# A mixture kernel's tile turn and side sums: banks of H in turns, earlier loads, a split copy of Y, five more rows on VectorE

**Profile.** One profiled execution on the slowest core, in us unless ns is written; L12 is line 12 of the kernel. 1 busy time (PEld: TensorE's weight loads), 2 busy tenths in 40 slices (PEclk: granted clock), 3 DMA queues, 4 the chain that ended last, 5 costly groups with the idle time before them and its releaser, 6 DMA issues.

```text
span 3330.8 us, 28895 instructions
## 1 busy us (share of the span) xinstructions
PE 2780.1 (83%) x7042; PEld 1212.1 (36%) x7042; DVE 2277.0 (68%) x5066; ACT 1355.4 (41%) x3752; POOL 1233.0 (37%) x1341
## 2 busy tenths in 40 slices
PE   7999787798779777977797779788978797879877
PEld 3445742343234223423342334233423342334311
DVE  2222448468777877787778767876788778777854
ACT  1211124643544354435443544364436443453333
POOL 0000014236334533453345334533453345333532
PEclk9999799999889998998899999988999999989999
DMA  6214339899999999999999999999999999999998
GB/s 211 90 66 171 129 138 400 298 400 413 418 421 388 421 420 420 389 417 415 419 395 416 417 420 393 418 418 413 390 421 418 414 391 421 413 409 395 406 420 369
DMA packets 185773, 1215.97 MB, mean 365 GB/s; under 512 B 22232, under 2 KB 22616, under 8 KB 46216
## 3 DMA queue, kind: packets, MB, share of 16 engines
q0 software_dynamic: 156672, 1140.92, 84.0%
q1 hardware_dynamic: 27904, 69.11, 5.8%
q10 hardware_dynamic: 1040, 4.19, 0.3%
HBM read 1200.28 MB, written 14.04 MB: 365 GB/s over the span
## 4 chain that ended last, share of the span: by engine, by line
PE 47%; DMA 27%; DVE 15%; ACT 5%; issue 4%; POOL 3%; DVEq 0%; SPq 0%; ACTq 0%; POOLq 0%
PE Y L912 23%; DMA big<-in_wuv,idx 16%; DMA slot<-in_wuv,idx 7%; PE S L864 7%; DVE big L1547 4%; PE S L840 4%; PE Y L660 3%; PE S L660 3%; DMA sam<-in_wuv,idx 3%; DVE slot L1547 2%; DVE work L1562 2%; POOL big L598 1%; DMA qpw<-qp_dram 1%; DVE sam L1547 1%; PE S L730 1%
## 5 line engine op out<-in xcount | busy, mean ns | idle before, releaser
L912 PE MATMUL Y<-big,diag 128*128 128x512 f32 (+1 forms) x2168 | 1082.8, 627 | 238.9 <-ACT diag L1101 232.3
L598 POOL DMA_INDIRECT big<-in_wuv,idx x622 | 604.4, 972 | 1107.9 <-PE Y L912 636.5
L1547 DVE CUSTOM_DVE_ANT_0 big<-S,big 128x1024 f32<-128x1024 f32 x622 | 759.9, 1224 | 342.2 <-DMA big<-in_wuv,idx 317.1
L1080 ACT ACTIVATE gel<-dots 128x1 f32<-128x1 f32 x1088 | 219.1, 201 | 1352.0 <-DVE dots L1547 1338.0
L912 PEld LDWEIGHTS Y<-big,diag 128*128 128x128 f32 (+1 forms) x2168 | 392.1, 192 | 837.5 <-issue 827.0
L912 PE MATMUL Y<-slot,diag 128*128 128x512 f32 (+1 forms) x1084 | 550.7, 632 | 127.7 <-ACT diag L1101 124.1
L1547 DVE CUSTOM_DVE_ANT_0 slot<-S,slot 128x1024 f32<-128x1024 f32 x311 | 380.7, 1224 | 159.4 <-DMA slot<-in_wuv,idx 146.4
L598 POOL DMA_INDIRECT slot<-in_wuv,idx x311 | 304.2, 978 | 474.4 <-PE Y L912 330.6
L1101 ACT ACTIVATE diag<-ident,amp 128x128 f32<-128x128 f32 x884 | 354.9, 401 | 29.0
L912 PEld LDWEIGHTS Y<-slot,diag 128*128 128x128 f32 (+1 forms) x1084 | 197.8, 194 | 429.2 <-issue 421.1
L912 PE MATMUL Y<-sam,diag 128*128 128x512 f32 (+1 forms) x540 | 272.0, 628 | 55.1 <-ACT diag L1101 53.6
(11 more groups left out here) (195 smaller groups left out, 2432.7 us busy)
## 6 DMA issues: line engine op xcount, KB each, us to landing
big<-in_wuv,idx POOLq DMA_INDIRECT x622, 10.0
big<-in_w_in SPq DMA_DIRECT2D x8, 1024.0 KB, 11.4
big<-in_wqT SPq DMA_DIRECT2D x4, 2048.0 KB, 8.0
slot<-in_wuv,idx POOLq DMA_INDIRECT x311, 10.0
big<-in_xT SPq DMA_DIRECT2D x9, 512.0 KB, 3.7
big<-in_x SPq DMA_DIRECT2D x9, 512.0 KB, 4.5
big<-in_mt SPq DMA_DIRECT2D x9, 512.0 KB, 5.2
qp_dram<-big SPq DMA_DIRECT2D x9, 512.0 KB
```

Source lines behind the costliest of these rows:

```text
L598: pool.indirect_dma_start(ring[s], None, wuv, bass.IndirectOffsetOnAxis(ap=idx[t % 2][:, k:k + 1], axis=0)).then_inc(row_landed[s], 16)
L912: mm = pe.matmul(Y[0:w, m * 512:(m + 1) * 512], diag[:, d * P:d * P + w], v_ring[s][:, m * 512:(m + 1) * 512], start=(k == 0), stop=(k == ...
L1080: act.activation(gel[:, s:s + 1], dots[:, s:s + 1], ACT.Gelu).then_inc(act_own, 1)
L1547: dot = dve.tensor_tensor_reduce(out=u_ring[s], in0=H[:, :], in1=u_ring[s], scale=1.0, scalar=0.0, op0=ALU.mult, op1=ALU.add, accum_out=do ...
```

**Old kernel.**

- time, median of 3 runs: 3338.9 us (3334.89 to 3344.88)
- the profiled execution's own time: 3332.66 us
- its span: 3330.8 us
- TensorE matmul (PE) busy: 2780.1 us (83%)
- VectorE (DVE) busy: 2277.0 us (68%)
- ScalarE (ACT) busy: 1355.4 us (41%)
- GpSimd (POOL) busy: 1233.0 us (37%)
- moved by DMA: 1215.97 MB, mean 365 GB/s

**Reference program.**

```python
h = rmsnorm(x, norm1_g); z = h @ w_in              # q | k | v | pooling branch
att = diff_attn(q, k, v)                           # 4 heads, two softmaxes each
x = x + concat([att, pool_y]) @ w_out              # called x1 in the kernel
xb = rmsnorm(x, norm2_g)                           # called H
s = einsum('thcd,hcnd->thcn', xb @ w_query, sub_keys)
# top 16 of 128 keys in both halves, top 16 of their 256 sums: 8 heads x 16 = 128 experts per row
a = einsum('td,thkd->thk', xb, w_u[eidx])
a = gelu(a) * softmax(top)
y = x + einsum('thk,thkd->td', a, w_v[eidx])       # w_u, w_v: 16384 x 1024
```

**Change tried.** Rows added by VectorE: the first list runs two steps short of the residual step (six more picks in one tile, two more in the others), and a second list of five picks around the x1 step is summed in `e1`, where x had stood, and added to Y in a step of its own. H of the next tile is written during its choice, into the bank that its projection and routing have used; the two pairs of banks change roles from tile to tile. The load of q and mask may start two steps earlier. ScalarE copies one half of Y and VectorE the other, after two early dot products instead of one.

```diff
-EARLY = 1
+EARLY = 2
-SIDE = [*range(2, 42, 3), *range(42, 54, 2)]
 # Plan
-        self.take = tuple(a + 2 for a in last)
-        self.top = self.take[0] + 2
+        self.take = tuple(a + 3 for a in last)
+        self.top = self.take[0] + 1
+FIRST = [[*range(2, 42, 3), *range(42, PLAN[t + 1].residual - 2, 2)] if 0 < t < LAST else [] for t in range(TILES)]
+SECOND = [[PLAN[t + 1].x1 - 1 + 2 * i for i in range(5)] if 0 < t < LAST else [] for t in range(TILES)]
+SECOND_SUM = [PLAN[t + 1].x1 + 11 if 0 < t < LAST else -1 for t in range(TILES)]
+def aside(t, k):
+    return k in FIRST[t] or k in SECOND[t]
...
-        H = S1
+        def work_bank(t):
+            return S1 if t > 0 and t % 2 == 0 else S0
+        def h_bank(t):
+            return S0 if t % 2 else S1
 # TensorE, g_step
-                    pe.wait_ge(y_free, n(y_free))
+                    pe.wait_ge(y_free, n(y_free, 2 if t > 0 else 1))
+                if k == SECOND_SUM[t]:
+                    pe.wait_ge(sum2_ready, n(sum2_ready))
+                    for m in range(2):
+                        mm = pe.matmul(Y[0:w, m * 512:(m + 1) * 512], ident[:, 0:w], e1[:, m * 512:(m + 1) * 512],
+                                       start=False, stop=False, skip_group_check=True)
+                    mm.then_inc(sum2_read, 1)
 # ScalarE
+            def finish(r):
+                act.wait_ge(y_ready, n(y_ready))
+                act.activation((aT if r == P else e0)[0:r, 512:1024], Y[0:r, 512:1024], ACT.Copy).then_inc(act_own, 1)
+                act.wait_ge(act_own, n(act_own))
+                act.sem_inc(y_free, 1)
+                act.sem_inc(y_store, 1)
 # VectorE, a_part
                     for q, u in at.choice(k):
                         top_part(t, q, u)
+                        if (q, u) == (3, 0):
+                            promote(t)
...
                     dve.sem_inc(gexp_in, 1)
+                    if t < LAST:
+                        dve.wait_ge(picked, n(picked, 3))
+                        dve.sem_inc(a_over, 1)
...
                     dve.sem_inc(gate_ready, 1)
-                    if t < LAST:
-                        dve.wait_ge(picked, n(picked, 3))
-                    dve.sem_inc(a_over, 1)
 # VectorE, add_row
-                dve.scalar_tensor_tensor(x1n, v_ring[s], amp[:, s:s + 1], x1n, ALU.mult, ALU.add).then_inc(dve_own, 1)
+                to = x1n if k in FIRST[t] else e1
+                if k == SECOND[t][0]:
+                    dve.tensor_scalar(e1, v_ring[s], amp[:, s:s + 1], None, ALU.mult).then_inc(dve_own, 1)
+                else:
+                    dve.scalar_tensor_tensor(to, v_ring[s], amp[:, s:s + 1], to, ALU.mult, ALU.add)\
+                        .then_inc(dve_own, 1)
...
-                if k == SIDE[-1]:
+                if k == FIRST[t][-1]:
                     dve.sem_inc(sum_ready, 1)
+                if k == SECOND[t][-1]:
+                    dve.sem_inc(sum2_ready, 1)
 # VectorE, between two tiles
-            def turn(t, last):
-                promote(last)
+            def turn(t):
                 for k in range(EARLY):
                     g_step(t, k)
                 finish(P, (t * PICKS - 1) % SN)
```

More of the change, by code:

```diff
@@ L179, with steps_of @@
 PLAN = [plan_of(t) for t in range(TILES)]
+FIRST = [[*range(2, 42, 3), *range(42, PLAN[t + 1].residual - 2, 2)] if 0 < t < LAST else [] for t in range(TILES)]
[3 more added lines that the diff above has]
+    return k in FIRST[t] or k in SECOND[t]
+def steps_of(t):
+    return PICKS if t < LAST else PICKS // 2
+DIAGS = [(t, k) for t in range(TILES) for k in range(steps_of(t)) if not aside(t, k)]
+DIAG_AT = {tk: i for i, tk in enumerate(DIAGS)}
 RESIDUAL = [16] + [PLAN[t + 1].residual for t in range(1, LAST)] + [16]
@@ L329, in build @@
         sam_s, sam_y = Y[:, 0:SW], Y[:, 512:1024]
-        route_bank = [S0[:, 0:512], S0[:, 512:1024]]
         pe_own, act_own, dve_own, pool_own = sem("pe_own"), sem("act_own"), sem("dve_own"), sem("pool_own")
@@ L422, in build @@
         sum_ready = sem("sum_ready")
+        sum2_ready, sum2_read = sem("sum2_ready"), sem("sum2_read")
         block = ctx.enter_context(nc.Block())
@@ L430, in bank_of @@
         def bank_of(c, t):
-            return S0[:, 512 * c:512 * c + P] if t == 0 else S0[:, 0:keys_of(t)]
+            return S0[:, 512 * c:512 * c + P] if t == 0 else work_bank(t)[:, 0:keys_of(t)]
         def tile_rows(t):
@@ L530, in y_out @@
                 r = tile_rows(t)
-                sp.wait_ge(y_store, n(y_store))
+                sp.wait_ge(y_store, n(y_store, 2))
                 sp.dma_start(y_all[t][0:r, :], (aT if r == P else e0)[0:r, :]).then_inc(stored, 16)
@@ L630, in _ @@
                     for q in (1, 2):
-                        u = k - LOOK_LAG - TOPU * q
+                        u = k - LOOK_LAG - TOPU * q - EARLY + 1
                         if t == 0 and 0 <= u < LOOKS:
@@ L831, in flip_att, with project @@
                 mm.then_inc(t_ready, 1)
-            def project(u):
+            def project(u, t):
                 c, m = divmod(u, 2)
@@ L839, in project @@
                 lhs = aT[:, c * P:(c + 1) * P] if c < HEADS else pyT[:, c - HEADS, :]
-                mm = pe.matmul(S0[:, m * 512:(m + 1) * 512], lhs, w_out_sb[:, c, m * 512:(m + 1) * 512],
+                mm = pe.matmul(work_bank(t)[:, m * 512:(m + 1) * 512], lhs, w_out_sb[:, c, m * 512:(m + 1) * 512],
                                start=(c == 0), stop=(c == DC - 1), skip_group_check=True)
@@ L852, in flip_x1, with route @@
                 mm.then_inc(t_ready, 1)
-            def route(u):
+            def route(u, t):
                 q, c = divmod(u, DC)
@@ L863, in route @@
                     pe.wait_ge(route_free, n(route_free))
-                mm = pe.matmul(route_bank[q % 2], aT[:, c * P:(c + 1) * P], w_route[:, c, q * 512:(q + 1) * 512],
+                mm = pe.matmul(work_bank(t)[:, q % 2 * 512:(q % 2 + 1) * 512], aT[:, c * P:(c + 1) * P], w_route[:, c, q * 512:(q + 1) * 512],
                                start=(c == 0), stop=(c == DC - 1), skip_group_check=True)
@@ L895, in a_part @@
                 for u in at.projects(k):
-                    project(u)
+                    project(u, t)
                 for m in range(2):
@@ L900, in a_part @@
                 for u in at.routes(k):
-                    route(u)
+                    route(u, t)
             def g_step(t, k, w, steps):
@@ L1063, in a_part @@
                         act.wait_ge(route_ready, n(route_ready))
-                        act.activation(work[:, q * 512:(q + 1) * 512], route_bank[q % 2], ACT.Copy, scale=r2)\
+                        if q == 2 and t > 1:
+                            act.wait_ge(sum2_read, n(sum2_read))
+                        act.activation(work[:, q * 512:(q + 1) * 512],
+                                       work_bank(t)[:, q % 2 * 512:(q % 2 + 1) * 512], ACT.Copy, scale=r2)\
                             .then_inc(act_own, 1)
@@ L1069, in a_part @@
                             act.sem_inc(route_free, 1)
-                        if q == 3:
+                        if q == 3 and t == 0:
                             act.sem_inc(s_free, 1)
@@ L1116, in _ @@
                     g_step(t, k, P)
-                    if t == 0 and k in (TOPU, 2 * TOPU, 3 * TOPU):
+                    if t > 0 and k == EARLY - 1:
+                        finish(P)
+                    if t == 0 and k - EARLY + 1 in (TOPU, 2 * TOPU, 3 * TOPU):
                         quarter_exp(k // TOPU)
@@ L1121, in _ @@
                 g_step(LAST, k, ROWS8)
+                if k == EARLY - 1:
+                    finish(P)
+            finish(ROWS8)
         @block.vector
@@ L1499, in a_part @@
                         dve.wait_ge(x1n_read, n(x1n_read))
-                    dve.tensor_tensor(x1n, e1 if t > 0 else x1n, S0[:, :], ALU.add).then_inc(dve_own, 1)
+                    dve.tensor_tensor(x1n, e1 if t > 0 else x1n, work_bank(t)[:, :], ALU.add).then_inc(dve_own, 1)
                     dve.wait_ge(dve_own, n(dve_own))
@@ L1530, in a_part, with promote @@
                     dve.sem_inc(gate_ready, 1)
-                    if t < LAST:
-                        dve.wait_ge(picked, n(picked, 3))
-                    dve.sem_inc(a_over, 1)
-            def promote(last=False):
+            def promote(t):
+                H = h_bank(t)
                 dve.scalar_tensor_tensor(H[:, :], x1n, r2, g2w[:, :], ALU.mult, ALU.mult).then_inc(dve_own, 1)
                 dve.wait_ge(dve_own, n(dve_own))
-                if last:
+                if t == LAST:
                     dve.tensor_copy(H[FOLD:ROWSF, :], H[0:ROWS8, :]).then_inc(dve_own, 1)
@@ L1546, in g_step @@
                 dve.wait_ge(row_landed[s], 16 * (use + 1))
-                dot = dve.tensor_tensor_reduce(out=u_ring[s], in0=H[:, :], in1=u_ring[s],
+                dot = dve.tensor_tensor_reduce(out=u_ring[s], in0=h_bank(t)[:, :], in1=u_ring[s],
```

(18 more changed lines are left out.)

**Estimate beforehand.** It took TensorE to bound the kernel from projection through routing and the transfers over most of a tile; of at most some 45 us of transfer shortfall in seven tiles it expected 37 gained: 3302 us, between 3284 and 3326.

**Effect.** The edit saved 0.93% of the run time.

The changed kernel takes 3308.34 us in the median (3303.92 to 3309.11, 4 runs), the kernel before 3337.21 us beside it: a ratio of 0.9907, 95% interval 0.9888 to 0.9926, 29 us less. The profiled execution took 3309.11 us with a span of 3307.1 us.

A forecast was written before the change was run, and what follows sets the result against it.

The forecast's parts named there:

- The main cause: From projection through routing: TensorE, busy for all 10 us, bounds the kernel while transfers fall to 344 and 400 GB/s.
- The turn brings next to nothing: Between tiles: H in the choice, the split copy and earlier loads bring next to nothing, transfers being at full rate.
- TensorE's time taken away: Projection to routing: seven picks fewer, one summing step more, at 1.72 us each; some 10 us less TensorE per tile.
- the fetch rate: Projection to routing: the gain ends at the transfers, 421 GB/s, about 2.5 us for a 1 MB fetch.
- VectorE has room: Projection to routing: VectorE takes the moved picks at 1.21 us each, being busy for about half of those stretches.
- the ceiling: Nearly all from projection to routing: transfers about 6 us a tile under 421 GB/s; at most some 45 over seven tiles.
- the norm of x1 on ScalarE: Around x1: ScalarE's chain will be felt where TensorE's lag hid it, helping hold the gain to 37 of 45 us.
- the late routing: Late routing steps: still at the fetch rate, 2.6 us a step on TensorE against 2.5 for the fetch.
- the two limits named: Projection to routing: ScalarE's chain for the norm of x1, and late routing, hold the gain to 37 of 45 us.
- The opposite case: Projection to routing: TensorE gets less clock and bounds again, VectorE's rows delay dot products; 3355 us, slower with 0.06.

**Why the prediction was right, and what it sized wrong.**

**The main cause.** Before the change TensorE set the pace from the projection to the routing: it was busy for all of a 10 us window while the transfers fell to 344 GB/s, against 421 in a window where it was busy for 7.82 us. Seven rows more per tile (eleven in one) went from TensorE to VectorE, and the same window then showed TensorE busy for 8.41 us and the transfers at 420 GB/s. The dot products of steps 50 to 100 (a step is one of the 128 picks of a tile) took 131.0 us a tile before and 126.4 us after. The rows moved alone, put into the old kernel, gave 0.9911 of its time; the whole change gave 0.9907, 3308.34 us where the old kernel took 3337.21. The rows are the gain.

**The turn brings next to nothing: right.** The prediction said that H in the choice, the split copy of Y and the earlier loads act where the transfers are at full rate already. The change without its rows took 1.0008 of the time of before. The step across the turn got 1.2 us shorter and the first ten steps 1.2 us longer: starting early moved the cost along. A likely reason is that the store of Y and the loads of q and mask share the transfers with the fetches; no run tested this.

**TensorE's time taken away: right in direction, not in exchange rate.** The change takes 53 rows off TensorE (six tiles with 7, one with 11) and adds 7 sums, at 1.72 us each: (53 - 7) x 1.72 = 79 us. (The profile shows 54 us less: the largest group of the matmuls that were left took 636 ns each where it took 627.) It saved 29. The prediction did not count on 79 but stopped the gain at the fetch rate, and that is what holds. The two rows per tile (six in one) ahead of the residual step alone gave 0.52%, the five rows around x1 alone 0.72%, both 0.93%; with either alone steps 50 to 100 took 127.5 and 127.2 us a tile, with both 126.4. The tile with eleven rows moved became 3.7 us shorter (337.0 to 333.3), those with seven 3.6.

**VectorE has room: right.** A row costs it 1.28 us (the chain shows 1.21 of it), the first row of the second sum 0.75. It is 71% busy where it was 68%, and what it waits for before a dot product is still the fetch: 235 + 112 + 56 = 403 us between 700 and 3200 us of the trace, against 449 before. These are its waits in the changed kernel there (line waited for: total, times, longest, in us):

```profile
DVE big L1580 <- DMA big<-in_wuv,idx: 235.2, 285, 2.2
DVE slot L1580 <- DMA slot<-in_wuv,idx: 112.1, 138, 2.2
DVE sam L1580 <- DMA sam<-in_wuv,idx: 55.9, 67, 2.0
...
DVE work L1530 <- PE Y L929: 8.4, 5, 2.9
```

The last line is the wait for TensorE ahead of x1. It was 25.1 us before.

**The size: 37 us forecast, 29 measured.** The prediction read from one tile that the transfers lie some 6 us short of 421 GB/s, nearly all of it from projection to routing. It took 45 us for seven tiles as the ceiling (seven times 6 is 42) and 37 as likely, because the norm of x1 on ScalarE and the late routing would keep the rest. The traces show which of these terms were right. Taking from the time of a stretch of steps the time that the bytes moved in it need at 421 GB/s leaves the shortfall of the transfers there, in us a tile, as means over tiles 1 to 6:

| kernel | steps 0-50 | 50-100 | 100-128 | whole tile |
|---|---|---|---|---|
| before | 0.8 | 6.7 | 0.0 | 7.5 |
| changed | 1.8 | 2.2 | 0.0 | 4.0 |
| changed, half of the late routing left out | 3.7 | 0.5 | 0.2 | 4.5 |
| changed, norm's square and root left out | 2.3 | 1.9 | 0.0 | 4.2 |

The shortfall was where the prediction put it, in the stretch from projection to routing, and the change took 4.6 us a tile out of steps 50 to 100 (131.0 to 126.4), some 32 us in seven tiles. The term that was mis-sized is what of this the whole tile keeps. The prediction counted it in full; in the traces about 1 us a tile came back elsewhere, mostly as 0.9 us in steps 10 to 40 (more than half of it from a single tile; 0.6 with the rows alone), so that a tile became 3.6 us shorter (331.0 to 327.4) where the forecast of 37 us needed 5.3. (The two traced executions lie 24 us apart, the medians 29.)

Of the two limits named, the late routing was there: it accounts for most of the 2.2 us left in steps 50 to 100, as told below. But relieving it brought no time. With four of its eight products left out in three quarters of the routing the shortfall there fell to 0.5 us, but the steps took 126.7 us even so, moving 53.1 MB where the changed kernel moved 52.3; the shortfall of steps 0 to 50 rose to 3.7, and the kernel took 0.9934 of the time of before. The norm was no limit that a run could show: without its square, its root and its table loads the kernel took 0.9929. Neither was faster than the change itself at 0.9907.

**The clock.** The opposite case was that TensorE, less full, would be granted less clock in the stretch and bound it again. It did not come: two 10 us windows there show a granted clock of 1.00, the level of 2.4 GHz, with TensorE busy for 8.41 and 8.81 us, and over steps 60 to 100 it is 0.98 or more in each of tiles 1 to 7. The low clock stays where it was, ahead of the stretch (0.66 before, 0.71 after, in the 10 us from 1300 us on); only the tile with eleven rows moved shows less of it in steps 50 to 60, 0.77 where it had 0.86. Over the whole execution the mean went from 0.953 to 0.946.

**What sets the pace now.** At 421 GB/s a fetch of 1 MB (1,048,576 bytes) takes 2.49 us and 50 of them 124.5 us. Steps 50 to 100 now take 126.4 us, and 126.6 and 126.7 us with the norm chain or half the late routing taken away. So this stretch is within 2 us a tile of the fetches. The 2 us lie for the most part in the late routing. In one tile the chain of waits stays on TensorE there from 1357.66 to 1416.28 us, at 1.72 us for a pick and 0.86 for a routing product, 2.58 us a step: 24 such steps a tile, each 0.09 us over a fetch, are some 2 us. The prediction had this step right, with 2.6 us against 2.5. The Trainium skill, "DMA: Bandwidth & Descriptors", section "Specifications", gives 435 GB/s as the ceiling of the fabric and some 358 as a core's share of memory; by this trace, 421 to 425 in many 10 us windows, the first is the one that bears on a core working alone. What holds the transfers back in steps 0 to 50, where the shortfall grows when the routing is relieved, was not tested.

**What to carry to other kernels.**

Where one engine holds back a stream that is otherwise bound by its transfers, the gain of relieving it is the stream's deficit in that stretch and not the engine's time removed: here 79 us of TensorE bought 29 us. Take the deficit step by step over several tiles, and look at the neighbouring stretches too, before and after: what one stretch gains, the next can lose again, here about 1 us of 4.6. And an engine that still lies on the chain of waits after such a change need not be worth relieving again: here TensorE lay on it for 59 us on end in one tile, and cutting its work there moved the loss into the next tile's steps and saved nothing. A run with that engine's work cut shows this at once.

**What was not expected of the hardware.**

The busy share of the DMA engines hardly tells how fast they move. In the kernel before, the 10 us in which TensorE set the pace moved 344 GB/s at a share of 0.98, and 10 us a little earlier 420 GB/s at 1.01. With half of the late routing left out, the 100 us from 1500 us on moved 402 GB/s at 1.00, where the changed kernel moved 418 at 1.01. The share counts the time that packets took. In the window of 344 GB/s the median packet of 8 KB took 309 ns, against 312 in that of 420 GB/s, but the mean was 371 ns against 314: one packet in ten took over 0.5 us there, and one of 513 in the other. What held these up, no run here shows.
